# Attention's keys: transposes two tiles behind the product, three key buffers, a multiply one tile behind its sum

### What does this kernel compute?

```python
def _mla_kv(ckv, kr, p, rope):
    kv = (_rms(ckv, p['mla_kv_norm_g']) @ p['mla_w_ukv']).reshape(b, n, MLA_HEADS, MLA_NOPE + MLA_DV)
    k_nope, v = jnp.split(kv, [MLA_NOPE], axis=-1)
    k_rope = jnp.broadcast_to(kr[:, :, None, :], (b, n, MLA_HEADS, MLA_ROPE))
    k = _rms(jnp.concatenate([k_nope, k_rope], axis=-1), p['mla_k_qk_g']).transpose(0, 2, 1, 3)
    k = k if rope is None else _axial_rope(k, rope)
    return k, v.transpose(0, 2, 1, 3)
```

### What does the change do?

The keys get a third buffer, and the roots a second. The transposes of a tile, and their copy-out, are issued two tiles behind the product in place of one. VectorE multiplies a tile by its roots after the sum of the next tile, ahead of that tile's rope, and no longer right after its own rope.

```diff
-            XK = [V(30304 + 768 * n, (MH, DQK)) for n in range(2)]
+            XK = [V(n, (MH, DQK)) for n in (30304, 31072, 48608)]
...
-            sx, rx = small[:, 8:16], small[:, 16:24]
+            sx, rx = small[:, 8:16], [small[:, 16:24], small[:, 152:160]]
...
-                    if j >= 2:
-                        e.wait_ge(S("la_xt"), n - 1)
+                    if j >= 3:
+                        e.wait_ge(S("la_xt"), n - 2)
...
-                    e.activation(SQK, XK[j % 2], ACT.Square).then_inc(S("la_sq"), 1)
-                    if j:
-                        keys_out(e, j - 1)
+                    e.activation(SQK, XK[j % 3], ACT.Square).then_inc(S("la_sq"), 1)
+                    if j >= 2:
+                        keys_out(e, j - 2)
                     if j >= 2:
                         q_copies(e, jo, j - 2)
+                keys_out(e, NJ - 2)
                 keys_out(e, NJ - 1)
...
+                    if j >= 3:
+                        e.wait_ge(S("la_xt"), n - 2)
+                    kr = TM[:, j, TM_KR:TM_KR + DR].unsqueeze(1).broadcast_to([P, MH, DR])
+                    e.tensor_copy(XK[j % 3][:, :, DN:DQK], kr).then_inc(S("la_kr"), 1)
+                    e.wait_ge(S("la_s"), n + 1)
                     if j >= 2:
-                        e.wait_ge(S("la_xt"), n - 1)
-                    kr = TM[:, j, TM_KR:TM_KR + DR].unsqueeze(1).broadcast_to([P, MH, DR])
-                    e.tensor_copy(XK[j % 2][:, :, DN:DQK], kr).then_inc(S("la_kr"), 1)
-                    e.wait_ge(S("la_s"), n + 1)
-                    if j:
-                        e.wait_ge(S("la_x"), n)
-                    rsqrt(e, rx, sx, EPS * DQK).then_inc(S("la_r"), 1)
+                        e.wait_ge(S("la_x"), n - 1)
+                    rsqrt(e, rx[j % 2], sx, EPS * DQK).then_inc(S("la_r"), 1)
...
+                def scaled(j):
+                    X = XK[j % 3]
+                    e.wait_ge(S("la_r"), kb + j + 1)
+                    e.tensor_tensor(X, X, rx[j % 2].unsqueeze(2).broadcast_to([P, MH, DQK]), ALU.mult).then_inc(S("la_x"), 1)
+
                 for j in range(NJ):
-                    n, X = kb + j, XK[j % 2]
+                    n, X = kb + j, XK[j % 3]
                     e.wait_ge(S("la_sq"), n + 1)
+                    if j:
+                        e.wait_ge(S("la_r"), n)
                     e.tensor_reduce(sx, SQK, AX.X, ALU.add).then_inc(S("la_s"), 1)
+                    if j:
+                        scaled(j - 1)
                     if j >= JC:
                         dve.step(e, rope(e, X, RTK, "k", j))
-                    e.wait_ge(S("la_r"), n + 1)
-                    e.tensor_tensor(X, X, rx.unsqueeze(2).broadcast_to([P, MH, DQK]), ALU.mult).then_inc(S("la_x"), 1)
                     if j >= 2:
                         q_turn(jo, j - 2)
+                scaled(NJ - 1)
...
                     if j + 1 < NJ:
                         turned(j + 1)
-                    if j:
-                        back(j - 1)
                     if j >= 2:
+                        back(j - 2)
                         q_mm(jo, j - 2)
+                back(NJ - 2)
                 back(NJ - 1)
```

More of the change, by code:

```diff
@@ L1378, in sc @@
                     e.wait_ge(S("la_mm"), n + 1)
-                    if j >= 2:
-                        e.wait_ge(S("la_xt"), n - 1)
+                    if j >= 3:
+                        e.wait_ge(S("la_xt"), n - 2)
                     for b in range(2):
                         kv = ps[:, 2 + 2 * (j % 2) + b, :].rearrange("p (h q) -> p h q", h=4)
-                        e.activation(XK[j % 2][:, 4 * b:4 * b + 4, 0:DN], kv[:, :, 0:DN], ACT.Copy).then_inc(S("la_cp"), 1)
+                        e.activation(XK[j % 3][:, 4 * b:4 * b + 4, 0:DN], kv[:, :, 0:DN], ACT.Copy).then_inc(S("la_cp"), 1)
                         e.activation(VV[:, j, 4 * b:4 * b + 4, :], kv[:, :, DN:DN + DV], ACT.Copy).then_inc(S("la_cp"), 1)
@@ L1594, in back @@
                     for h in range(MH):
-                        mm = e.transpose(ps[0:DQK, 6 + h // 4, P * (h % 4):P * (h % 4) + P], XK[j % 2][:, h, :], ident)
+                        mm = e.transpose(ps[0:DQK, 6 + h // 4, P * (h % 4):P * (h % 4) + P], XK[j % 3][:, h, :], ident)
                     mm.then_inc(S("la_xt"), 1)
```

### What does the profiler show before the change?

The page is one execution under the profiler, slowest core; times in us unless marked ns, Lnnn a source line. Parts: engine busy times, 40 slices in busy tenths (PEclk is TensorE's granted clock), DMA queues, the critical chain, the costliest instruction groups (busy, mean ns, idle before and its releaser), DMA issues. The chain is left out here.

```text
span 4618.3 us, 54289 instructions
## 1 busy us (share of the span) xinstructions
PE 4051.2 (88%) x21820; PEld 2915.9 (63%) x21820; DVE 1456.4 (32%) x2993; ACT 1065.2 (23%) x2269; POOL 637.8 (14%) x798
## 2 busy tenths in 40 slices
PE   8999679689989599999997899657798895999998
PEld 3467568456655399999997468657465543444444
DVE  1011576555542411111111101666455514111111
ACT  2100431356641011111110200430565510000000
POOL 0000375300000001101100000564200000000000
PEclk9999756789989799999999999656899996999999
DMA  6433110000023367777774210200000043899896
GB/s 206 141 119 132 40 35 1 13 1 1 1 78 109 122 222 251 244 245 241 245 242 154 70 23 24 57 2 13 1 1 1 1 160 123 308 313 319 313 313 205
DMA packets 316334, 587.71 MB, mean 127 GB/s; under 512 B 28915, under 2 KB 68659, under 8 KB 315139
## 3 DMA queue, kind: packets, MB, share of 16 engines
q1 hardware_dynamic: 305412, 547.62, 33.9%
q0 software_dynamic: 10752, 37.75, 3.8%
HBM read 547.43 MB, written 37.91 MB: 127 GB/s over the span
## 5 line engine op out<-in xcount | busy, mean ns | idle before, releaser
L2108 PE MATMUL ps<-arena 128*128 128x160 f32 x4096 | 561.2, 300 | 3.7 <-DVE arena L2201 3.7
L2108 PEld LDWEIGHTS ps<-arena 128*128 128x128 f32 x4096 | 558.9, 191 | 4.0 <-issue 3.8
L2144 PE MATMUL ps<-arena 128*128 128x512 f32 x1024 | 444.8, 595 | 2.9 <-DVE arena L2201 2.9
L545 PE MATMUL ps<-arena 128*128 128x256 f32 (+3 forms) x1856 | 384.0, 368 | 0.0
L1652 PE MATMUL ps<-arena 96*128 96x512 f32 (+1 forms) x800 | 337.1, 558 | 51.0 <-ACT arena L1402 48.5
L545 PEld LDWEIGHTS ps<-arena 128*128 128x128 f32 x1856 | 332.9, 191 | 62.6 <-issue 20.9
L2144 PEld LDWEIGHTS ps<-arena 128*128 128x128 f32 x1024 | 195.7, 191 | 249.1 <-issue 249.1
L1402 ACT ACTIVATE arena<-ps,small 128x512 f32<-128x512 f32 (+1 forms) x400 | 275.6, 696 | 317.4 <-DVE small L1571 302.0
L489 PE MATMUL ps<-arena 128*128 128x512 f32 (+1 forms) x896 | 337.0, 536 | 3.1 <-DMA arena<-in_w_in 3.1
L1255 PE MATMUL ps<-arena 64*128 64x64 f32 (+1 forms) x2160 | 222.2, 397 | 92.7 <-POOL arena L1018 64.4
L1652 PEld LDWEIGHTS ps<-arena 96*128 96x128 f32 x800 | 151.0, 201 | 212.4 <-ACT arena L1402 111.2
(11 more groups left out here) (332 smaller groups left out, 4451.3 us busy)
## 6 DMA issues: line engine op xcount, KB each, us to landing
arena<-in_ex_w_gate SPq DMA_DIRECT2D x64, 2048.0 KB, 7.8
arena<-in_ex_w_up SPq DMA_DIRECT2D x64, 2048.0 KB, 12.8
arena<-in_ex_w_down SPq DMA_DIRECT2D x64, 2048.0 KB, 9.7
arena<-in_ada_w SPq DMA_DIRECT2D x42, 1024.0 KB, 7.2
arena<-in_w_in SPq DMA_DIRECT2D x20, 512.0 KB, 4.8
arena<-nmd SPq DMA_DIRECT2D x18, 512.0 KB, 4.5
xnd<-arena SPq DMA_DIRECT2D x18, 512.0 KB, 2.9
arena<-in_w_out SPq DMA_DIRECT2D x4, 2048.0 KB, 10.4
```

Of the source, the lines that this page charges most:

```text
L545: mm = e.matmul(ps[:, 4 + m % nb, c0:c1], hT[:, k, j * P:(j + 1) * P], tview(n)[:, k, c0:c1], start=k == 0, stop=k == KD - 1)
L2108: mm = e.matmul(ps[:, 3 + f % 3, 256 * n:256 * n + tw], w[:, k, f * P:(f + 1) * P], XT[:, k, 0:tw], start=k == 0, stop=k == KD - 1)
L2144: mm = e.matmul(ps[:, 2 + 2 * h + n, :], XT[:, k, 0:P], w[:, k, 512 * h:512 * h + 512], start=k == 0, stop=k == KD - 1)
```

### How long did it take before?

| what | us |
|---|---|
| median of three runs | 4617.71 (4616.89 to 4626.27) |
| the profiled execution's own time | 4620.09 |
| span of its trace | 4618.3 |
| PE busy | 4051.2 (88% of the span) |
| DVE, ACT, POOL busy | 1456.4, 1065.2, 637.8 |
| first layer, from 860 to 945 us: PE, DVE, ACT, POOL busy in 85 us | 55.59, 39.50, 44.31, 26.57 |
| second layer, starts of the ten squares (`L1391`) | 3238.31, 3242.70, 3249.37, 3253.71, 3264.44, 3269.07, 3278.42, 3282.70, 3293.24, 3297.56 |

### What was predicted before the run?

The key loop was taken as bound by TensorE's order in long gaps and GpSimd's ring in short ones. Savings of 2.4, 2.5, 2.0 and 0.4 less 1.0 and 0.6 net 5.7 us a layer, 11.4 in all: 4606 us, within 4597 to 4616.

### Faster or slower?

New time over old: 0.9983, so close to no change.

With the change the kernel takes 4614.84 us (median of 20 runs, 4608.90 to 4618.88) where the kernel before takes 4621.49 (20 runs, 4616.89 to 4630.14). The ratio is 0.9983, with a 95% interval of 0.9976 to 0.9990: 0.17% less. The profiled execution took 4612.48 us and its trace spans 4610.5 us, 7.8 less than before.

What follows compares the result with a forecast made beforehand.

Steps and rivals of the forecast that it cites:

- The long gaps: Key loop, second layer: gaps between squares set by TensorE's order; late transposes cut them by 2.4, 2.5, 0.4 and 2.0 us.
- a ring that the change keeps: Key loop, short gaps: GpSimd's rope copy, ScalarE's square, the sum and roots, about 4.3 us, stay as they are.
- 1.0 us of this, at tile 3: Key loop: about 1.0 us given back, as tile 3's product stands behind the first transposes and the query product.
- 5.7 us from the second layer: Net saving per layer in the key loop, estimated on second-layer gaps; 11.4 us for both layers.
- The tail: End of the key loop: 0.6 us given back per layer, two multiplies and the rope in line after the last sum.
- The strongest way to the other side: Shifted order idles TensorE elsewhere, more tiles run slow products: loops lose about 20 us, win 11; 4627 us, no separate chance.

### Why was the prediction right in direction and range, and where its steps missed?

Predicted were 4606 us, 11.4 us less, within 4597 to 4616, with 0.60 on faster by over 0.2%. Measured were 4614.84 us, 6.65 less than 4621.49 before: inside the range near its upper end, and a ratio of 0.9983 (0.9976 to 0.9990). It is faster, but by 0.17%, which is the outcome within 0.2% that the prediction gave 0.34.

**The main cause.** Moving the key transposes two tiles behind the product, with the buffers for it, saves TensorE's wait for VectorE's multiply; VectorE's multiply, moved a tile later and right behind the next sum, gives a good part of that back, mostly since it holds up GpSimd's root chain. With the late transposes kept and the multiply put back behind its own roots, the kernel took 4608.11 us, a ratio to before of 0.9964 (0.9950 to 0.9977), against 4612.80 and 0.9980 (0.9971 to 0.9989) for the changed kernel on the same chip. The intervals overlap, but the slowest of those five runs, 4608.57 us, lies below eight of the eleven of the changed kernel, and the traces are plain: the two key loops take 161.55 us before, 156.48 with the change and 147.07 without the lag. TensorE's idle time that ended with the multiply was 83.0 us before, 44.7 with the change and 5.9 without the lag (weight loads and matmuls counted apart). Late transposes and buffers together are worth 14.5 us in the loops, and the lag costs 9.4 of them: 6.7 in the gaps that GpSimd's held-up chain sets, 1.6 after the last square, where more multiplies and transposes stand in line, and 0.9 net in the other long gaps.

**The long gaps.** The prediction said that the gaps between squares of 6.67, 10.73, 9.35 and 10.54 us in the second layer would lose 2.4, 2.5, 0.4 and 2.0, or 7.3 in all. They lost 1.74, 2.12, 1.38 and 2.54, or 7.78. The mechanism held for three of the four. In the second of them the key copy-out, which had waited 1.63 us for the transposes, followed the square with no wait. Without the lag the first gap fell to 4.30 and 4.29, as the prediction has it; the 4.93 measured with the change is again GpSimd's held-up add. The gap of 9.35 owes most of its 1.38 to the lag and not to the late transposes, since without the lag it still took 9.08.

**The step that missed.** The prediction called the short gaps of 4.3 us "a ring that the change keeps" (its four durations add up to 4.14 us). The four short gaps behind the long ones became 5.0 to 5.1 us, 2.6 in all in the second layer. The prediction gave back 1.0 us of this, at tile 3, but for another reason, that tile's product standing behind the first transposes; no run shows that term, as without the lag the gap to tile 3 was 4.28 and 4.29 us. In that ring GpSimd adds a constant to the sums and takes the root, copies the rope part, and then ScalarE squares and VectorE sums. The change put VectorE's multiply right behind the sum, at the moment when GpSimd starts its add. The add took 0.87 us in place of 0.24 and ended 0.10 us after the multiply. The ring kept its members but not their durations. With the multiply moved behind the rope, the add in those gaps took 0.24 or 0.41 us and the gaps 4.45 to 4.63; with a sum of 0.54 us from one SBUF operand put ahead of the multiply, the add took 0.24 and the root 2.43 in place of 1.67.

The Trainium skill, page "SBUF — State Buffer", section "Who interferes with whom", states that "A DVE instruction with two SBUF inputs contends with a GpSimd instruction that reads SBUF", and that the order of issue decides which of the two waits. Where VectorE's multiply, which reads keys and roots from SBUF, started first, the trace agrees, with 0.87 us for the add beside it and 0.24 beside a sum with one operand. Where GpSimd's root started first, it does not: a multiply that ran wholly within a root of 1.80 us took 0.96 us, and the measurement decides.

**The second layer stood for both.** The prediction took its 5.7 us from the second layer and doubled it. By the traces the loop gained 4.25 us there and 0.82 in the first. The first layer's long gaps lost 4.6 us and not 7.3: its gap of 9.86 us became 9.98, since one key product took 3.51 us where the second layer's took 2.14. The granted clock of the loop went from 0.83 to 0.80 in the first layer and from 0.80 to 0.85 in the second, between the levels of 1.2 and 2.4 GHz. Behind the first tile's product TensorE waited up to 5.2 us at a time before and 3.98 after, and a tile's key product took from 1.88 to 3.62 us in either kernel, the long ones on different tiles. That the shifted order decides which products run slow fits these rows, but no run shows it by itself.

**The tail.** Predicted were 0.6 us more after the last square, for two multiplies and a rope in line. It was 0.99 and 0.78.

**Where luck helped.** The loops saved 5.07 us by the traces, less than half of the 11.4. Another 2.7 of the 7.8 us between the traces lie outside the loops, in stages that no step of the prediction covers. With the loops' saving alone the time would have been about 4616.4 us (an estimate: 4621.49 less 5.07), just above the range.

**The strongest way to the other side**, TensorE slowed in more places at a cost of 20 us, did not happen: the loops became shorter in both layers, and the mean granted clock of the whole trace was 0.898 before and 0.899 after.

**What stays open.** Attention behind the loops has the same instructions, yet was 5.2 us shorter in the first layer and 2.7 longer in the second, in both traces of the changed kernel to 0.1 us; the kernel before was traced once. With the lag undone it was 441.0 and 399.9 us against 437.3 and 398.3 for the changed kernel, so that 5.3 of the 9.4 us that the loops won did not reach the span. How the clock and the order of the loop bring this about was not settled. Late transposes with only two key buffers were not tried, nor three buffers without late transposes. The trace before speaks against a gain from the third buffer by itself: ScalarE's key copies waited 50.7 us there for TensorE's product, and no wait of theirs or of GpSimd's rope copy is put down to the transposes that free a buffer.

### What carries over to other kernels?

Where GpSimd stands in a ring of short instructions, look at what VectorE starts at the same moment: a VectorE operation with two SBUF operands put there lengthened the ring by most of its own remaining time (0.63 of 0.77 us on the add, 0.76 of 0.91 on the root), even if VectorE has nothing else to do. Fill VectorE's free time where GpSimd is busy within an instruction or idle, and ahead of GpSimd's start put an operation with one SBUF operand or none. When a change has two parts, cost the rival resource of each part by itself; here one part was worth nearly three times the whole in the loops (14.5 us against 5.07), and the other took 9.4 us of it back.

### What did the runs show of the hardware?

GpSimd's add of 128x8 elements took 0.24 or 0.41 us in the loops of the kernel before, and 0.87 or 0.88 when VectorE's two-operand multiply of 0.95 us had started 0.18 us ahead of it, ending about 0.1 us behind the multiply. The root, started 0.04 us behind the multiply, took 2.43 us in place of 1.67.

The other way round little happened. In the kernel before, rope operations with two SBUF operands that started while the root was running took 0.42 to 0.44 us, and the root itself 1.67 to 1.80. With the multiply moved behind the rope, a whole multiply ran within a root, in the timeline of layer 2:

```profile
3286.59 1.80 POOL L154 TENSOR_TENSOR small<-small,cst 128x8 f32<-128x8 f32 x1
...
3287.36 0.96 DVE L1535 TENSOR_TENSOR arena<-arena,small 128x768 f32<-128x768 f32 x1
```

So the hold-up in these traces falls on the GpSimd instruction that starts just behind VectorE's multiply, and the root, once under way, did not hold VectorE for its 1.67 to 1.80 us.
